# Transposing h by SBUF to SBUF DMA behind the first phase, and seven PSUM banks for the matmul groups

### What does this kernel compute?

```python
def layer(x, ...):
    h = rmsnorm(x, g_pre_mix)
    z = h @ w_in                      # 1024 -> 4608: a 512, u 1024, v 1024, ga 1024, gb 1024
    ya = pool_mixer(a)                # trailing means, per-group linear
    yb = u * (tril(W_s) layernorm(v) + b_s)   # u, v through gelu, chunks of 128
    m = sigmoid(ga) * (ya @ w_ba) + sigmoid(gb) * (yb @ w_bb)
    x = x + rmsnorm(m @ w_out, g_post_mix)
    f = square(relu(rmsnorm(x, g_pre_ffn) @ w_up)) @ w_down
    return x + rmsnorm(f, g_post_ffn)
```

### Which lines change?

Phase 0 still transposes its 17 tiles on TensorE. The other 119 tiles go from `htok` to `hT` by a transposing DMA that SyncE issues behind the store and load of a tile (behind mixer phases), or behind all stores and loads of the boundary (behind channel mixer phases). `htok` has a third place, which VectorE takes again when the DMA of three tiles earlier has landed. Bank B_T joins the ring of matmul groups once phase 0 is over. One scratch tile of ScalarE's squares is dropped, and both kinds of squares share the other, with waits in order.

```diff
-ROT = 6
+NH = 3
+
+ROT = 7
 B_T, B_AUX = 6, 7
...
 def plan_banks():
     users = [None] * ROT
-    serial = 0
+    users[B_T] = (0, "T", 16)
+    b = 0
...
             key = (p, g[0], g[1])
-            BANK[key] = serial % ROT
-            BEFORE[key] = users[serial % ROT]
-            users[serial % ROT] = key
-            serial += 1
+            if p == 0 and b == B_T:
+                b = 0
+            BANK[key] = b
+            BEFORE[key] = users[b]
+            users[b] = key
+            b = (b + 1) % ROT
...
-        htok = [sb(f"htok{i}", [128, 1024], BF16) for i in range(2)]
+        htok = [sb(f"htok{i}", [128, 1024], BF16) for i in range(NH)]
         sqj = sb("sqj", [128, 1024], BF16)
-        stj = sb("stj", [128, 1024], BF16)
...
         def hT_wait(e, serial):
...
             if serial < 6:
                 e.wait_ge(dve_hT, serial + 1)
+            elif serial < 17:
+                e.wait_ge(act_hT, serial - 6 + 1)
             else:
-                e.wait_ge(act_hT, serial - 6 + 1)
+                e.wait_ge(hT_in[serial % 17], 16 * (serial // 17))
+
+        def htok_free(e, serial):
+
+            old = serial - NH
+            if old >= 17:
+                e.wait_ge(hT_in[old % 17], 16 * (old // 17))
+            elif old >= 0:
+                e.wait_ge(pe_T, old + 1)
...
-                        elif makes_h(p - 1):
-                            i = part(p - 1, s, "t")
-                            if i is not None:
-                                transpose_h(h_serial(p - 1, i))
...
-                    act.activation(out=stj[:, :], in_=oT[:, i, :], func=AF.Square, accum_out=dst).then_inc(act_st, 1)
-                i = part(q, s, "t")
-                if i is not None:
-                    copy_h(h_serial(q, i))
+                    act.activation(out=sqj[:, :], in_=oT[:, i, :], func=AF.Square, accum_out=dst).then_inc(act_st, 1)
...
                 if i is not None:
                     serial = h_serial(q, i)
-                    v.wait_ge(pe_T, serial - 1)
+                    htok_free(v, serial)
...
+            def transpose_h(q, i):
+                serial = h_serial(q, i)
+                tile = tile_no(q, i)
+                sp.wait_ge(dve_h, serial + 1)
+                sp.dma_start_transpose(out=hT[:, :, tile * 128:(tile + 1) * 128], in_=htok[serial % NH][:, :]).then_inc(
+                    hT_in[tile], 16)
...
                     elif q + 1 < LAST:
                         load_x(q + 1, i + NX - n)
+                    if makes_h(q) and not is_ffn(q) and i:
+                        transpose_h(q, i - 1)
+                if makes_h(q):
+                    for i in range(n) if is_ffn(q) else (n - 1,):
+                        transpose_h(q, i)
```

More of the change, by code:

```diff
@@ L324, in build @@
         act_hT, dve_hT, dve_aux = sem("act_hT"), sem("dve_hT"), sem("dve_aux")
+        hT_in = [sem(f"hT_in{i}") for i in range(17)]
         act_sq0, act_ln0, act_rr0 = sem("act_sq0"), sem("act_ln0"), sem("act_rr0")
@@ L350, in bank_read @@
             p, kind, idx = key
+            if kind == "T":
+                return act_hT, idx - 6 + 1
             m = mixno(p)
@@ L475, in part @@
                 first, pitch = base + 6 + 2 * (n - 1) + 3, 1
-            elif part_name == "t" and not kind0(q):
-                first, pitch = base + 6 + 2 * (n - 1) + 4, 1
             else:
-                first, pitch = base + {"p1": 0, "p2": 3, "st": 6, "h": 5, "t": 7}[part_name], 2
+                first, pitch = base + {"p1": 0, "p2": 3, "st": 6, "h": 5}[part_name], 2
             i, off = divmod(s - first, pitch)
@@ L503, in transpose_h @@
             def transpose_h(serial):
-                q = serial % 2
+                q = serial % NH
                 pv = ps[B_T][:, :].bitcast(BF16).rearrange("p (c t) -> p c t", c=8)
@@ L587, in need_h @@
                 def need_h(i):
-                    if i > hT_seen[0]:
-                        hT_wait(pe, h_needed(p, i))
-                        hT_seen[0] = i
+                    while hT_seen[0] < i:
+                        hT_seen[0] += 1
+                        hT_wait(pe, h_needed(p, hT_seen[0]))
                 slab_seen = set()
@@ L768, in boundary @@
                         act.wait_ge(act_sq, tb + i)
+                    if tb and i == 0:
+                        act.wait_ge(act_st, min(tb, tiles_before(NPHASE - 3)))
                     if i == 0:
@@ L780, in boundary @@
                     act.wait_ge(dve_p2, tb + i + 1)
-                    if tb + i:
+                    if i:
                         act.wait_ge(act_st, tb + i)
+                    else:
+                        act.wait_ge(act_sq, tb + nt(q))
                     tile = tile_no(q, i)
                     dst = ms[:, tile:tile + 1] if kind0(q) else ssq[:, i:i + 1]
-                    act.activation(out=stj[:, :], in_=oT[:, i, :], func=AF.Square, accum_out=dst).then_inc(act_st, 1)
-                i = part(q, s, "t")
-                if i is not None:
-                    copy_h(h_serial(q, i))
+                    act.activation(out=sqj[:, :], in_=oT[:, i, :], func=AF.Square, accum_out=dst).then_inc(act_st, 1)
             def out_free(p, i):
@@ L1021, in h_of_input @@
             def h_of_input(serial, i):
-                if serial >= 2:
-                    v.wait_ge(pe_T, serial - 1)
-                v.scalar_tensor_tensor(out=htok[serial % 2][:, :], in0=oT[:, i, :], scalar=rr[:, i:i + 1], in1=g_pre[:],
+                htok_free(v, serial)
+                v.scalar_tensor_tensor(out=htok[serial % NH][:, :], in0=oT[:, i, :], scalar=rr[:, i:i + 1], in1=g_pre[:],
                                        op0=ALU.mult, op1=ALU.mult).then_inc(dve_h, 1)
@@ L1064, in boundary @@
                         v.wait_ge(dve_p2, tb + i + 1)
-                        v.tensor_tensor(out=htok[serial % 2][:, :], in0=oT[:, i, :], in1=g_pre[:], op=ALU.mult).then_inc(dve_h, 1)
+                        v.tensor_tensor(out=htok[serial % NH][:, :], in0=oT[:, i, :], in1=g_pre[:], op=ALU.mult).then_inc(dve_h, 1)
                     else:
-                        v.scalar_tensor_tensor(out=htok[serial % 2][:, :], in0=oT[:, i, :], scalar=rr[:, i:i + 1],
+                        v.scalar_tensor_tensor(out=htok[serial % NH][:, :], in0=oT[:, i, :], scalar=rr[:, i:i + 1],
                                                in1=g_pre[:], op0=ALU.mult, op1=ALU.mult).then_inc(dve_h, 1)
```

### What does the profiler show before the change?

How to read it: one execution, slowest core, us unless ns; L and a number is a source line. 1 busy time by engine, 2 the same in 40 slices (tenths; PEclk the granted TensorE clock), 3 DMA queues, 4 the chain that set the end, 5 groups by cost and what they waited for, 6 DMA issues and landing times.

```text
span 3842.2 us, 63540 instructions; the slowest of 8 cores (3819.5 to 3842.2 us)
## 1 busy us (share of the span) xinstructions
PE 3704.3 (96%) x22273; PEld 2115.1 (55%) x22273; DVE 1669.9 (43%) x3582; ACT 1420.9 (37%) x2736; POOL 320.9 (8%) x374
## 2 busy tenths in 40 slices
PE   6999899999999989999999999999999999999998
PEld 3555555546455565455545556545555555655563
DVE  4654831314356473041454756404226475540322
ACT  3444432423334444142333443423324444342232
POOL 1000000000000000000000000000110000000000
PEclk9999999999999999999999999999999999999999
DMA  9788888889777888797978688879897877986987
GB/s 168 110 147 148 159 136 157 159 123 178 119 142 130 144 172 137 138 175 112 179 120 151 123 145 170 157 118 176 123 167 128 138 146 126 171 159 99 168 127 160
DMA packets 424933, 557.95 MB, mean 145 GB/s; under 512 B 14404, under 2 KB 375284, under 8 KB 424560
## 3 DMA queue, kind: packets, MB, share of 16 engines
q0 software_dynamic: 371232, 379.15, 68.4%
q1 hardware_dynamic: 53392, 174.72, 14.0%
HBM read 858.38 MB, written 75.49 MB: 243 GB/s over the span
## 4 chain that ended last, share of the span: by engine, by line
PE 79%; DVE 9%; issue 5%; DMA 5%; ACT 1%; SPq 1%; DVEq 0%; POOL 0%; ACTq 0%; POOLq 0%
PE ps L715 24%; PE ps L704 23%; PE ps L666 10%; PE ps L695 6%; PE ps L686 5%; DMA wslot<-w_bb 3%; PE ps L616 3%; PE ps L676 3%; PE ps L628 2%; PE ps L513 1%; PE ps L636 1%; DVE ps L1266 1%; DMA wslot<-w_down 1%; DMA wslot<-w_up 1%; DVE R L1147 1%
## 5 line engine op out<-in xcount | busy, mean ns | idle before, releaser
L704 PE MATMUL ps<-hT,wslot 128*128 128x384 bf16 (+1 forms) x6144 | 950.8, 317 | 0.6 <-DMA wslot<-w_up 0.6
L715 PE MATMUL ps<-wslot,R 128*128 128x512 bf16 x4352 | 949.1, 379 | 2.1 <-DMA wslot<-w_down 2.1
L704 PEld LDWEIGHTS ps<-hT,wslot 128*128 128x128 bf16 x6144 | 600.1, 98 | 342.3 <-issue 0.9
L1298 DVE TENSOR_TENSOR R<-R 128x384 bf16<-128x384 bf16 (+1 forms) x768 | 262.0, 346 | 1089.2 <-ACT R L913 1086.1
L715 PEld LDWEIGHTS ps<-wslot,R 128*128 128x128 bf16 x4352 | 423.6, 98 | 503.1 <-issue 2.6
L913 ACT ACTIVATE R<-ps 128x384 bf16<-128x384 f32 (+1 forms) x768 | 363.0, 473 | 469.9 <-PE ps L704 469.5
L666 PE MATMUL ps<-hT,wslot 128*128 128x384 bf16 (+1 forms) x3072 | 534.5, 318 | 0.6 <-DMA wslot<-w_in 0.5
L666 PEld LDWEIGHTS ps<-hT,wslot 128*128 128x128 bf16 x3072 | 294.9, 98 | 160.5 <-issue 5.6
L900 ACT ACTIVATE sg<-ps 128x384 bf16<-128x384 f32 (+1 forms) x384 | 181.2, 474 | 506.4 <-PE ps L666 391.0
L919 ACT ACTIVATE oT<-ps 128x512 f32<-128x512 f32 x136 | 81.3, 598 | 583.1 <-PE ps L715 583.1
L686 PE MATMUL ps<-R,wslot 128*128 128x384 bf16 (+1 forms) x1536 | 270.2, 323 | 14.4 <-DMA wslot<-w_bb 14.4
(11 more groups left out here) (124 smaller groups left out, 3069.5 us busy)
## 6 DMA issues: line engine op xcount, KB each, us to landing
wslot<-w_in POOLq DMA_DIRECT2D x108, 1024.0 KB, 10.8
wslot<-w_up POOLq DMA_DIRECT2D x96, 1024.0 KB, 10.1
wslot<-w_down POOLq DMA_DIRECT2D x96, 1024.0 KB, 13.7
yp<-oT SPq DMA_DIRECT2D x128, 512.0 KB, 7.8
xin<-yp SPq DMA_DIRECT2D x111, 512.0 KB, 10.0
wslot<-w_bb POOLq DMA_DIRECT2D x24, 1024.0 KB, 17.0
wslot<-w_out POOLq DMA_DIRECT2D x24, 1024.0 KB, 14.6
wslot<-w_ba POOLq DMA_DIRECT2D x12, 1024.0 KB, 8.9
```

What stands on the lines that cost most here:

```text
L704: last = pe.matmul(bank[:, 0:N], lhsT=w[:, k, j % 4 * 128:(j % 4 + 1) * 128], rhs=hT[:, k, t0 + n0:t0 + n0 + N], start=k == 0, stop=k == 7)
L715: last = pe.matmul(bank[:, 0:512], lhsT=fT[:, ks * 8 + k, i * 128:(i + 1) * 128], rhs=w[:, k, :], start=ks == 0 and k == 0, stop=ks == 3 a ...
L1298: v.tensor_tensor(out=fT[:, j, n0:n0 + N], in0=fT[:, j, n0:n0 + N], in1=fT[:, j, n0:n0 + N], op=ALU.mult).then_inc(dve_sq, 1)
```

### How fast was the old version?

| what | value |
|---|---|
| time, median of 3 runs (lowest, highest) | 3843.41 us (3843.13, 3857.5) |
| profiled execution's own time | 3843.22 us |
| its span on the slowest core | 3842.2 us |
| TensorE matmul (PE) busy | 3704.3 us, 96% |
| TensorE weight load (PEld) busy | 2115.1 us, 55% |
| VectorE (DVE) busy | 1669.9 us, 43% |
| ScalarE (ACT) busy | 1420.9 us, 37% |
| granted TensorE clock, mean of the slowest core | 0.989 |

### What was expected?

The prediction took TensorE to bound the kernel, its matmuls filling 96% of the span. Its terms, 3843 - 54 (transposes) - 8 (bank and ScalarE) + 10 (added waits), gave 3791 us; it forecast 3790 us, range 3750 to 3890.

### What happened to the run time?

The kernel now needs 1.2% less time.

Over the executions in which neither die ran at a lower clock than the other, the changed kernel takes 0.9877 of the time before, 95% interval 0.9848 to 0.9906. The profiled execution took 3793.04 us, its slowest core 3792.0 us. The median of three such executions is 3793.0 us; 3790 us was forecast.

What follows compares the result with a forecast made beforehand.

Steps and rivals of the forecast that it cites:

- The price of one transpose: On TensorE: each tile's transposes hold it for 0.45 us, so 119 tiles take 54 us off the path setting the end.
- The 8 us for the seventh bank and a lighter ScalarE: Matmul groups waiting for VectorE get more room and ScalarE loses 119 copies: 8 us less for both together.
- The 10 us of added waits: At TensorE's groups that wait for w_bb (14.4 us before): 10 us more in the likeliest case, from late weights.
- The load of a transposing DMA: On the DMA queues: 3.9 to 7.2 us on 16 engines a tile, 460 to 860 us for 119, about 675 us free.
- The upper bound: DMA load of one tile: 1024 pieces of 256 bytes at 113 ns each, 7.2 us on 16 engines.
- the way to a slower kernel: Each transpose holds all DMA queues about 8 us, weights pace mixer phases: about 3930 us; slower by over 0.5% had chance 0.27.
- Latency: Of the DMA transposes: hidden, since h is read two phases after it is made; no time was added for it.

### Why was the prediction right, and which terms were not?

**The main cause.** TensorE set the pace, and 119 tile transposes of it went to the DMA engines. Its busy time fell by 54.0 us (3704.3 to 3650.3), and the kernel by 1.2%, about 47 us. On the slowest cores of the two profiled executions the span fell by 50.2 us, and TensorE's own time accounts for 49.9 of it: 54.0 us less busy, 8.2 us more of waits for DMA (31.8 to 40.0) and 4.1 us less of waits for VectorE (89.1 to 85.0). The same 119 transposes were also put back on TensorE as work that nobody reads, with the DMA transposes still doing the real ones and six banks for the matmul groups. That raised the time from 3794.2 us (six banks without them) to 3838.6 us, which is the kernel before (3840.5 us on that chip; ratio 0.9993, interval 0.9970 to 1.0016). So the rest of the change together has no effect that these runs can tell from zero.

**The price of one transpose was right.** It was taken as the distance of 0.45 us from the start of the transposes to the start of the next group, not from the 0.61 us from the start of the first of the eight to the end of the last, which overlaps the next group. 119 x 0.45 = 54 us is the fall in busy time. As time of the kernel the run with the transposes put back shows 44.4 us, or 0.37 us a tile.

**The 8 us for the seventh bank and a lighter ScalarE were wrong: they are about zero.** The prediction took 8 us off for both together. With six banks and DMA transposes the ratio to the kernel before was 0.9874 (3794.2 us), with seven 0.9877 (3793.0 us). TensorE's wait for VectorE at the spatial gate is not for want of a bank. With seven banks it is spread over the u projection, the pool mixer and the gate groups, 14.5 + 12.2 + 6.8 = 33.5 us; with six it sits on the spatial gate and the pool mixer, 17.2 + 16.4 = 33.6 us. A place more lets TensorE go on a little longer, but VectorE stays behind for the whole stretch (in one spatial gate of the kernel before it was busy 34.7 of 40 us), so the wait comes later and doesn't go. Without ScalarE's copies the kernel before took 3839.1 us instead of 3840.5: ScalarE's 118 us were off the path.

Waits of TensorE for VectorE did fall, from 89.5 to 84.8 us in the mean of the eight cores, but with six banks they are 85.1 us. What went is a wait that the transposes themselves had for VectorE's `htok` before the change (total us, times, longest us):

```profile
PE ps L513 <- DVE htok L1067: 4.6, 3, 1.8
```

The sum of the prediction left these 4.6 us out. So its hit within 3 us is in part luck: a gain of 8 us that did not come stands against a gain of 4 to 5 us that it did not name, and against added waits put a little too high (8.2 us on the slowest cores).

**The 10 us of added waits were right in size and wrong in cause.** They were put down to weights that come late because of the transposes' load. TensorE's waits for DMA did rise, from 28.0 to 37.7 us in the mean of the cores. But with the transposes left out altogether they were 37.4 us, and the kernel took 3790.3 us. With TensorE's own transposes put back beside the DMA ones they fell to 25.3 us, from 33.9 us with six banks and no such transposes. So these waits go with TensorE's transposes and not with the load of the DMA ones. The likely way, which no run shows by itself, is that a faster TensorE reaches the next weight slab sooner, and slabs that came just in time come a little late. In the runs this gives back part of the 54 us.

**The load of a transposing DMA was overrated.** The prediction's bounds were 3.9 and 7.2 us of 16 engines for a tile. In the trace the packet time of the hardware queue rose from 538 to 823 us of 16 engines, 285 us for 119 tiles or 2.4 us for one. The upper bound priced pieces of 256 bytes at the time of a packet of the weight queue. The packets under 512 B rose by 125,664, 1056 a tile where 1024 were assumed, so their number was about right, but each is far cheaper than the 113 ns assumed: 285 us x 16 / 125,664 is 36 ns. The weights do feel the load: a slab of w_down lands in 16.8 us, in 13.7 before the change and in 13.0 with the DMA transposes left out (medians). Yet the way to a slower kernel, DMA engines full for 8 us a tile and weights that set the pace, did not come about. In a stretch where the engines are full, TensorE does not wait. It is one of the changed kernel in which two batches of six tiles, h behind channel mixer phases, are issued for transposing, at 765 and at 917 us (the columns are start and end, length, busy us of PE, PEld, DVE, ACT and POOL, then granted clock, DMA share and GB/s):

```profile
740.00:940.00 200.00, 200.00 (x1172) 113.54 (x1170) 65.40 (x159) 57.51 (x123) 19.67 (x23) 1.00 1.07 173
```

The DMA share is 1.07, which a sum of overlapping packet times can reach, and TensorE is busy in all 200 us. The weight slabs are asked for early enough there.

The Trainium skill, in "DMA: Bandwidth & Descriptors", section "Latency and other measured facts", gives 261 GB/s for DMA transposes whose middle dimension is not contiguous. Taken for this transfer, that figure makes an estimated 1.0 us of a tile of 262,144 bytes. The trace has 2.4 us of 16 engines' time for one, beside weight loads on the same engines, so the measurement decides here; no run has a transpose alone on them.

**Latency did not matter, as forecast.** A transposed tile lands 14.2 us after its issue, and h is read two phases later. VectorE's wait for a place in `htok` stayed at about 100 us (105.3 for TensorE before, 102.5 for the DMA now). It vanished from the list when the DMAs were left out, and the time was 3790.3 us against 3793.0: VectorE's wait for `htok` costs nothing that these runs can tell.

**What stays open.** What the DMA transposes cost in time can't be told. Without them the kernel took 3790.3 us against 3793.0 with them, which is less than the spread of the executions; by the ratios, 0.9852 and 0.9877, it is up to about 10 us, with intervals that overlap and only two executions without them. The third place in `htok` and the scratch tile that both kinds of squares now share were not run by themselves; they stand in the run with the transposes put back, whose time is that of the kernel before.

### What carries over to other kernels?

On an engine that is busy 96% of the span, as TensorE here, work that can go elsewhere is worth its distance between starts (0.45 us a tile), less what comes back as the faster engine waits more for its inputs (54 us of work gave about 44 to 50 us of time). Ask for each such gain which wait grows when the engine gets ahead, and whether an added load or the new pace causes it; a run without the added load tells the two apart. Before you count on another buffer, look whether its reader is behind for a whole stretch: here a seventh bank only moved 33.5 us of wait to later groups.

### What did the runs show of the hardware?

A transposing DMA of 128x1024 bf16 kept the issuing queue much longer than a plain one: 4.8 us in the median of 119, 12.4 us at most, where a store beside one was issued in 0.34 us and a load in 0.64 us. By its median (an estimate) that is 119 x 4.8 = 571 us of SyncE's queue, which this kernel can spare: SyncE's stores and loads about kept their landing times, as the page of the changed kernel has it (7.8 us before for the store of a tile, 10.0 us for its load):

```profile
yp<-oT SPq DMA_DIRECT2D x128, 512.0 KB, 8.0
xin<-yp SPq DMA_DIRECT2D x111, 512.0 KB, 10.6
```
